# Input products of layer 0 as seven block products in place of eight, with their weights requested earlier

## What was changed

Each chunk, 1024 by 256, times the 256 tokens is taken as a 2 by 2 by 2 block product (contraction halves of 512, token halves of 128, feature halves of 128). It is computed with seven block products in place of eight. A block product is four matmuls of 128 by 128 with 128 moving columns. VectorE makes four sums of token blocks once (`XSUM`), and four sums of weight blocks for every chunk (`WSUM`), each 128 by 512. ScalarE copies four partial 128 by 128 blocks per chunk out of PSUM (`PART`), and VectorE makes the four output blocks from PSUM and these copies. The reciprocal of `ICN` now stands in VectorE's order behind the blocks of chunk 1. Chunks 2 to 5 have buffers of their own, requested as soon as `x` is loaded; chunks 6 and 7 go where chunks 0 and 1 were. Semaphore counts elsewhere follow from this.

```diff
+        blocks = Area(flat, 0, 6144)
+        XSUM = blocks(4, 4, P)
+        WSUM = blocks(2, 4, 4, P)
+        PART = WT[:, 0:4, :]
...
-        def stream(sp, src, n0, tile0, count):
...
-        def project_channels(pe, x, base, chunks, tile0):
...
-        def project_tokens(pe, x, base, chunks, tile0, by_head=False):
...
-        def copy_tiles(s, dst, tile0, iters):
...
         WOUT = [flat[:, 6144:8192], flat[:, 8192:10240], WB[:, 0, :], WB[:, 1, :]]
+        PAIR1, PAIR2, PAIR3 = [m.rearrange("p (k c) -> p k c", k=KT) for m in (
+            flat[:, 6144:10240], AR[:, 10240:14336], AR[:, 0:4096])]
...
+        def load_pair(sp, pair, buf, loaded):
+            for half in range(2):
+                ks = slice(4 * half, 4 * half + 4)
+                sp.dma_start(buf[:, ks, :], w_in[:, ks, pair * 512:pair * 512 + 512]).then_inc(loaded[half], 16)
+        def w_loaded(c, kh):
+            sem_ = ((s_wl[0], s_wr[0]), (s_wl[1], s_wr[1]), s_wo, s_wo, (s_lw, s_lg), (s_lw, s_lg),
+                    (s_wl[0], s_wr[0]), (s_wl[0], s_wr[0]))[c][kh]
+            return sem_, 32 if c >= 6 else 16
+        def sums(c, n):
+            return 2 * n if c == 0 else 4 + 4 * c + n
         def sp_mix0(sp):
             for t in range(TT):
                 sp.dma_start(X[:, t, :], a["x"][0][t * P:(t + 1) * P, :]).then_inc(s_x[t], 16)
-            stream(sp, w_in, 0, 0, 8)
+            load_chunk(sp, w_in, 0, 0)
+            sp.wait_ge(s_x[TT - 1], 16)
+            load_chunk(sp, w_in, 1, 1)
+            load_pair(sp, 1, PAIR1, s_wo)
+            load_pair(sp, 2, PAIR2, (s_lw, s_lg))
+            sp.wait_ge(s_pj, 7 * 1 + 5)
+            sp.wait_ge(s_ws, sums(1, 4))
+            load_pair(sp, 3, PAIR3, (s_wl[0], s_wr[0]))
...
+            sp.wait_ge(s_pj, 7 * 3 + 5)
+            sp.wait_ge(s_ws, sums(3, 4))
             for c in range(2):
                 sp.dma_start(WOUT[c].rearrange("p (k c) -> p k c", k=KT),
                              w_out[:, :, c * CB:(c + 1) * CB]).then_inc(s_wo[c], 16)
+            sp.wait_ge(s_pj, 7 * 7 + 5)
+            sp.wait_ge(s_ws, sums(7, 4))
             for c in range(2):
-                sp.wait_ge(s_pj, 2 * (8 + c) - 2)
                 load_chunk(sp, w_out, c, 2 + c)
+            sp.wait_ge(s_att, SCORES[1])
             moe[0]["prefetch"](sp)
             sp.wait_ge(s_cat, 4)
             moe[0]["load_expert"](sp, 1, 1)
-            sp.wait_ge(s_o, 2)
+            sp.wait_ge(s_att, HEADS[1])
...
+        S1, S2, S4, S3 = [XSUM[:, n, :, :] for n in range(4)]
+        def x_block(t, kh):
+            return xT[:, 4 * kh:4 * kh + 4, t * P:(t + 1) * P]
+        def w_block(c, kh, f):
+            if c < 2:
+                return chunk(c)[:, 4 * kh:4 * kh + 4, f * P:(f + 1) * P]
+            at = (c % 2) * CB + f * P
+            return (PAIR1, PAIR2, PAIR3)[c // 2 - 1][:, 4 * kh:4 * kh + 4, at:at + P]
+        def weight_sums(c):
+            return [WSUM[:, c % 2, n, :, :] for n in range(4)]
+        def region(c, n):
+            return PS[:, (0, 4, 0, 4, 0, 4, 4, 0)[c] + n, 0:P]
+        def out_block(c, t, f):
+            if c < 6:
+                return UQK[:, 2 * c + f, t * P:(t + 1) * P]
+            return V0[:, t, (c - 6) * CB + f * P:(c - 6) * CB + (f + 1) * P]
+        def pe_blocks(pe, c):
+            t1, t2, t4, t3 = weight_sums(c)
+            def product(x, w, n, start):
+                for k in range(4):
+                    sides = (w[:, k, :], x[:, k, :]) if c < 6 else (x[:, k, :], w[:, k, :])
+                    ins = nc.tensor.matmul(region(c, n), *sides, start=(start and k == 0), stop=(k == 3),
+                                           skip_group_check=True)
+                return ins
+            if c == 6:
+                pe.wait_ge(s_pe, 4 + 2 * 6)
+            elif c == 7:
+                pe.wait_ge(s_zm, 4)
+            pe.wait_ge(*w_loaded(c, 0))
+            product(x_block(0, 0), w_block(c, 0, 0), 0, True).then_inc(s_pj, 1)
+            pe.wait_ge(*w_loaded(c, 1))
+            product(x_block(0, 1), w_block(c, 1, 0), 1, True).then_inc(s_pj, 1)
+            pe.wait_ge(s_ws, sums(c, 1))
+            product(S1, t1, 2, True).then_inc(s_pj, 1)
+            pe.wait_ge(s_ws, sums(c, 2))
+            pe.wait_ge(s_part, 4 * c + 1)
+            product(S2, t2, 0, False).then_inc(s_pj, 1)
+            pe.wait_ge(s_ws, sums(c, 3))
+            pe.wait_ge(s_part, 4 * c + 2)
+            product(S4, w_block(c, 1, 1), 2, False).then_inc(s_pj, 1)
+            product(x_block(1, 1), t4, 3, True).then_inc(s_pj, 1)
+            pe.wait_ge(s_ws, sums(c, 4))
+            pe.wait_ge(s_part, 4 * c + 3)
+            product(S3, t3, 0, False).then_inc(s_pj, 1)
+        def act_part(s, c, n):
+            if n == 0:
+                if c:
+                    s.wait_ge(s_c0, 2 * c - 1)
+                s.wait_ge(s_pj, 7 * c + 1)
+            elif n == 1:
+                s.wait_ge(s_pe, 4 + 2 * c)
+                s.wait_ge(s_pj, 7 * c + 3)
+            elif n == 2:
+                s.wait_ge(s_pj, 7 * c + 4)
+            else:
+                s.wait_ge(s_pj, 7 * c + 7)
+            nc.scalar.copy(PART[:, n, :], region(c, (0, 2, 0, 0)[n])).then_inc(s_part, 1)
+        def dve_token_sum(v, link, n):
+            V = nc.vector
+            a, b, op = [(x_block(1, 0), x_block(1, 1), ALU.add), (S1, x_block(0, 0), ALU.subtract),
+                        (x_block(0, 1), S2, ALU.subtract), (x_block(0, 0), x_block(1, 0), ALU.subtract)][n]
+            if n in (1, 2):
+                v.wait_ge(s_ws, 2 * n - 1)
+            V.tensor_tensor(XSUM[:, n, :, :], a, b, op).then_inc(s_ws, 1)
+        def dve_weight_sum(v, c, n):
+            t1, t2, t4, t3 = weight_sums(c)
+            if n == 0:
+                v.wait_ge(*w_loaded(c, 0))
+            elif n == 1:
+                v.wait_ge(*w_loaded(c, 1))
+                v.wait_ge(s_ws, sums(c, 1))
+            elif n == 2:
+                v.wait_ge(s_ws, sums(c, 2))
+            a, b = [(w_block(c, 0, 1), w_block(c, 0, 0)), (w_block(c, 1, 1), t1), (t2, w_block(c, 1, 0)),
+                    (w_block(c, 1, 1), w_block(c, 0, 1))][n]
+            nc.vector.tensor_tensor(weight_sums(c)[n], a, b, ALU.subtract).then_inc(s_ws, 1)
+        def dve_block(v, c, t, f):
+            V = nc.vector
+            if (t, f) == (0, 0):
+                v.wait_ge(s_part, 4 * c + 1)
+                v.wait_ge(s_pj, 7 * c + 2)
+                V.tensor_tensor(out_block(c, t, f), region(c, 1), PART[:, 0, :], ALU.add).then_inc(s_c0, 1)
+            elif (t, f) == (0, 1):
+                v.wait_ge(s_part, 4 * c + 3)
+                v.wait_ge(s_pj, 7 * c + 5)
+                V.tensor_tensor(out_block(c, t, f), region(c, 2), PART[:, 2, :], ALU.add).then_inc(s_pe, 1)
+            elif (t, f) == (1, 0):
+                v.wait_ge(s_pj, 7 * c + 6)
+                v.wait_ge(s_part, 4 * c + 4)
+                V.tensor_tensor(out_block(c, t, f), PART[:, 3, :], region(c, 3), ALU.subtract).then_inc(s_c0, 1)
+            else:
+                v.wait_ge(s_pj, 7 * c + 7)
+                V.tensor_tensor(out_block(c, t, f), region(c, 0), PART[:, 1, :], ALU.add).then_inc(s_pe, 1)
         def pe_mix0(pe):
             pe.wait_ge(s_const, 1)
             busy(0, 6)
@@ -708,30 +796,33 @@
             pe_transpose(pe, 0, 1)
             busy(0, 2)
             pe.wait_ge(s_xT, 4)
-            project_channels(pe, xT, 0, 6, 0)
+            for c in range(6):
+                pe_blocks(pe, c)
...
             scores(0)
-            project_tokens(pe, xT, 6, 2, 12)
+            for c in range(6, 8):
+                pe_blocks(pe, c)
             scores(1)
             turn_weights(0)
...
-            s.wait_ge(s_xT, 4)
-            copy_tiles(s, UQK, 0, 3)
+            for c in range(6):
+                for n in range(4):
+                    act_part(s, c, n)
+            act_part(s, 6, 0)
...
+            act_part(s, 6, 1)
             nc.scalar.activation(BET[:, :, 0:P], ZM[:, :, 0:P], ACT.Sigmoid).then_inc(s_sig, 1)
+            act_part(s, 6, 2)
+            act_part(s, 6, 3)
             for n in range(4):
-                s.wait_ge(s_pj, 12 + n + 1)
-                nc.scalar.copy(V0[:, n % 2, (n // 2) * CB:(n // 2) * CB + CB], PS[:, 4 + n, 0:CB]).then_inc(s_pe, 1)
+                act_part(s, 7, n)
             turned(0)
...
-            v.wait_ge(s_const, 2)
-            nc.vector.reciprocal(ICN[:, :, :], ICN[:, :, :]).then_inc(s_l0c, 1)
-            for q in range(TT):
-                v.wait_ge(s_z, q + 1)
+            v.wait_ge(s_xT, 4)
+            for n in range(4):
+                dve_token_sum(v, link, n)
+                dve_weight_sum(v, 0, n)
...
+            for c in range(8):
+                if c == 6:
+                    masked(0)
+                elif c == 7:
+                    stick_weights(0)
+                dve_block(v, c, 0, 0)
+                if c < 7:
+                    for n in range(4):
+                        dve_weight_sum(v, c + 1, n)
```

(112 more changed lines are left out.)

## What the kernel has to compute

```python
def _even_mixer(x, w_in, pool_w, pool_scale, w_out):
    b, s, _ = x.shape
    hcat = x @ w_in
    u, q, k, v = jnp.split(hcat, [POOL_WIDTH, POOL_WIDTH + SB_WIDTH, POOL_WIDTH + 2 * SB_WIDTH], axis=-1)
    y_pool = _pool_mixer(u, pool_w, pool_scale)
    ...
    y_sb = _stick_breaking(to_heads(q), to_heads(k), to_heads(v))
    ...
    return jnp.concatenate([y_pool, y_sb], axis=-1) @ w_out
```

## Where the time went without the edit

| what | value |
|---|---|
| time, median of 3 (range) | 1314.84 us (1314.1 to 1316.3) |
| profiled execution: time, span | 1317.43 us, 1315.7 us |
| granted TensorE clock, mean | 0.997 of full speed |
| busy: PE, PE weight load | 1298.4 us (99%), 753.6 us (57%) |
| busy: DVE, ACT, POOL | 437.3 us, 262.0 us, 80.9 us |
| chain that ended last, by engine | PE 94%, DVE 3%, others 3% |

### One profiled run, no edit

How to read it: one execution, slowest core, us unless ns; L and a number is a source line. 1 busy time by engine, 2 the same in 40 slices (tenths; PEclk the granted TensorE clock), 3 DMA queues, 4 the chain that set the end, 5 groups by cost and what they waited for, 6 DMA issues and landing times.

```text
span 1315.7 us, 23435 instructions
## 1 busy us (share of the span) xinstructions
PE 1298.4 (99%) x9788; PEld 753.6 (57%) x9788; DVE 437.3 (33%) x960; ACT 262.0 (20%) x522; POOL 80.9 (6%) x125
## 2 busy tenths in 40 slices
PE   9999999999999999999999999999999999999997
PEld 8889444435534443549688998834444353444533
DVE  2145122222312222228664665422223132222313
ACT  1232211111111111113432330211111111111111
POOL 7302000000000000000002201100000000000001
PEclk9999999999999999999999999999999999999999
DMA  5698799999999999996542016799999999999995
GB/s 180 167 380 324 304 421 419 422 422 422 422 405 422 422 421 422 422 399 192 180 161 99 4 38 269 312 384 418 422 422 422 422 410 417 422 421 422 422 422 214
DMA packets 98823, 450.38 MB, mean 342 GB/s; under 512 B 16192, under 2 KB 45504, under 8 KB 49088
## 3 DMA queue, kind: packets, MB, share of 16 engines
q1 hardware_dynamic: 98752, 449.34, 85.0%
HBM read 448.26 MB, written 1.05 MB: 342 GB/s over the span
## 4 chain that ended last, share of the span: by engine, by line
PE 94%; DVE 3%; SPq 1%; DMA 1%; ACT 1%; issue 0%; POOL 0%; DVEq 0%; POOLq 0%
PE PS L1964 31%; PE PS L2006 17%; PE PS L2014 10%; PE PS L1935 7%; PE PS L538 4%; PE PS L500 3%; PE PS L1426 2%; PE PS L1451 2%; PE PS L1412 2%; PE PS L1978 2%; PE PS L1986 1%; PE PS L1605 1%; PE PS L1589 1%; PE PS L2021 1%; PE PS L2093 1%; DMA RING<-in_ab_w_out 1%
## 5 line engine op out<-in xcount | busy, mean ns | idle before, releaser
L2324 DVE TENSOR_TENSOR y_parts<-PS,y_parts 128x512 fp32r<-128x512 f32 x128 | 88.6, 692 | 216.7 <-ACT y_parts L2226 216.7
L2298 DVE SCALAR_TENSOR_TENSOR AR<-AR,PS 128x256 f32<-128x256 f32 x64 | 30.8, 481 | 380.5 <-ACT AR L2204 380.5
L2014 PE MATMUL PS<-y_parts,token_map 128*128 128x512 f32 x496 | 143.2, 415 | 0.0
L2014 PEld LDWEIGHTS PS<-y_parts,token_map 128*128 128x128 f32 x496 | 84.6, 188 | 61.3 <-issue 49.4
L2006 PE MATMUL PS<-AR 128*64 128x512 f32 x512 | 116.9, 598 | 0.0
L2006 PE MATMUL PS<-RING,AR 128*64 128x512 f32 x384 | 116.8, 598 | 0.0
L2226 ACT CAST y_parts<-PS 128x512 fp32r<-128x512 f32 x128 | 75.1, 586 | 171.9 <-PE PS L2006 171.9
L1964 PE MATMUL PS<-RING,xT 128*64 128x512 f32 x480 | 108.2, 592 | 0.4 <-issue 0.4
L1964 PE MATMUL PS<-AR,xT 128*64 128x512 f32 x480 | 108.2, 592 | 0.3 <-issue 0.3
L1964 PE MATMUL PS<-AR 128*64 128x512 f32 x480 | 108.1, 592 | 0.0
L1964 PE MATMUL PS<-RING,AR 128*64 128x512 f32 x480 | 108.1, 592 | 0.0
(11 more groups left out here) (332 smaller groups left out, 1548.1 us busy)
## 6 DMA issues: line engine op xcount, KB each, us to landing
RING<-in_moe_w_gate SPq DMA_DIRECT2D x64, 1024.0 KB, 11.3
RING<-in_moe_w_up SPq DMA_DIRECT2D x64, 1024.0 KB, 13.4
AR<-in_moe_w_gate SPq DMA_DIRECT2D x64, 1024.0 KB, 12.5
AR<-in_moe_w_up SPq DMA_DIRECT2D x64, 1024.0 KB, 14.5
AR<-in_moe_w_down SPq DMA_DIRECT2D x64, 1024.0 KB, 13.3
RING<-in_moe_w_down SPq DMA_DIRECT2D x48, 1024.0 KB, 14.1
GB<-in_moe_w_down SPq DMA_DIRECT2D x16, 1024.0 KB, 14.8
AR<-in_ab_w_in SPq DMA_DIRECT2D x16, 512.0 KB, 4.6
```

The costliest lines, as they stand in the source:

```text
L2014: ins = nc.tensor.matmul(PS[:, 2 * t + h, :], OHT[:, half, t, :], YS[:, n, h * 512:(h + 1) * 512], start=False, stop=True, skip_group_chec ...
L2298: nc.vector.scalar_tensor_tensor(out=HH[0:2 * B, :].rearrange("p (k j) -> p k j", k=FT), in0=by_row(SIL[0:2 * B, :]), scalar=GC[:, buf:buf ...
L2324: nc.vector.tensor_tensor(YS[:, 1, h * 512:(h + 1) * 512], PS[:, 5 + h, :], YS[:, 0, h * 512:(h + 1) * 512], ALU.subtract).then_inc(q["low ...
```

## Expected

TensorE was taken to bound the kernel where the change acts, its 128 matmuls running without a gap. Terms -2.9 - 0.5 + 0.5 + 4.2 + 1.5 = +2.8 us gave 1317.6 us, range 1312.5 to 1322.5 us.

## Timing with the edit

| | time, median (range) | profiled span | granted clock |
|---|---|---|---|
| before | 1315.01 us (1314.1 to 1316.3) | 1315.7 us | 0.997 |
| changed | 1328.22 us (1326.35 to 1331.09) | 1329.4 us | 0.991 |

The account below looks back on a forecast made before the run.

Parts of the forecast that it names:

- The products take 52.9 us, at 118 ns a record: TensorE's input products: 448 records at 118 ns take 52.9 us in place of 55.8 us, 2.9 us less.
- the prediction's counter case: Short matmuls at half of 218 ns, another 4 us less, reciprocal costing only 4.2 us: near 1312.0 us; faster 0.15.
- The reciprocal begins at 27.25 us: VectorE's reciprocal cannot begin before GpSimd's constants at 27.25 us and ends at 33.8 us; VectorE idles from 23.1 us.
- 4.2 us of waiting: TensorE's third product of chunk 3, from about 30.7 us, waits for the first weight sum at about 34.9 us.
- Another 1.5 us: Fifth product of chunk 3 waits 1.5 us: ScalarE's partial copy needs chunk 2's output blocks, behind the other sums.
- 0.5 us lost at the start, 0.5 us saved on the output weights: Chunk 0's fifth product waits about 0.5 us behind eight sums; earlier output weights save the 0.5 us load wait.
- Later chunks should keep their pace: Chunks after chunk 3, with the scores and the transposes, keep their pace; no time added.

## Review

### Why the prediction was wrong

The prediction was 1317.6 us, from 1312.5 to 1322.5 us, with "slower" the likeliest; the measured 1328.22 us lies outside. It named the right place and the right first cause, VectorE held back by the constants and the reciprocal. It gave TensorE's waits there 5.7 us (4.2 and 1.5); with the clock that they cost they came to 14.4 us (9.8 and 4.6). Two steps failed: the reciprocal's start, read from the kernel before, which made the wait too short, and the clock, which was put at nothing without a reason. With 8.8 us in place of the 4.2 us the sum would have given 1322.2 us, still inside the range; the clock's 4.6 us on top give 1326.8 us (estimates from these figures).

The main cause of the measured outcome is VectorE's wait for GpSimd's constants, with the reciprocal behind it, placed between chunks 1 and 2. VectorE idled 8.60 us and then worked 6.55 us, and the weight sums of chunk 3 came 8.80 us after TensorE wanted them. Without both, with GpSimd writing the finished table and nothing changed in TensorE's work, the kernel took 1313.49 us, 2.9 us less than before. With the wait alone it took 1321.38 us, 5.0 us more than before; with the reciprocal's work alone 1315.78 us, no different from before. (Each is compared with the kernel before on the same chip: 1316.34 us for the first two, 1315.78 us for the third.) By the start of the output product, the wait alone costs 7.4 us, the work alone 1.9 us, and both one behind the other 14.5 us. The two are worth more together because VectorE's slack can be spent only once, and because the clock is then low for longer: it costs 4.6 us with both, and 2.8 us with the wait alone. The late sums also meet GpSimd's pooling, which the reciprocal releases at the same moment: the four of chunk 3 took 4.84 us, where they took 2.86 us with the reciprocal's work alone.

Point by point:

- "The products take 52.9 us, at 118 ns a record": they ran at 112 ns, so 448 records are 50.0 us, against 55.6 us before by the starts of the matmuls. The saving was 5.6 us and not 2.9; the prediction's counter case, a record at half of 218 ns, was nearer. The 118 ns was busy time divided by records, over short groups of the expert stage in the kernel before. Busy time runs to the end of the last matmul of each group, which overlaps what follows. By the starts of two groups, the same shape kept the same pace there, 1.79 us for 16 records:

```profile
111.24 1.95 PE L2093 MATMUL PS<-xT,RING 128*128 128x128 f32 x16
113.03 1.90 PE L2087 MATMUL PS<-WR,xT 128*128 128x64 f32 x16
```

- "The reciprocal begins at 27.25 us": this is the first step that failed. The time was read from the kernel before, in which VectorE idled while GpSimd made the constants. The change itself slowed GpSimd: 14 selects went from 415 to 662 ns beside VectorE's sums, the constants came at 31.19 us, and the first sum of chunk 3 with them, 3.9 us later. The Trainium skill, page "SBUF — State Buffer", section "Who interferes with whom", says that a VectorE instruction with two SBUF inputs contends with a GpSimd instruction that reads SBUF, and not with one that only writes it. This trace agrees: the selects grew by 60%, the memsets stayed at 154 ns. Four operations that did not grow beside an idle VectorE (4.53 us) took 5.15 us where VectorE was at its sums, in the kernel without wait and reciprocal.
- "4.2 us of waiting": it was 8.80 us, 3.9 us of the difference for the later constants and the rest because TensorE, at 112 ns, came to the third product of chunk 3 at 29.7 us and not at 30.7 us, while the sum itself was ready 0.3 us sooner than reckoned.
- "Another 1.5 us" of waiting at the fifth product: 1.0 us in two waits, at the fourth and the fifth.
- The clock was not in the sum: this is the second step that failed. During the wait the granted clock fell to 0.50, the lower of its two levels (1.2 GHz of 2.4). It was back at 1.00 near 48 us, and 40 records took 9.0 us in place of 4.5. With the wait filled with idle matmuls the clock stayed at 1.00, yet the input products ended only 2.2 us earlier: VectorE was late anyhow, and half of the slow time was hidden behind it. By the Trainium skill, page "TensorE: Matmul & The Clock Gate", section "What's actually happening", the clock gate follows how busy TensorE has recently been; this trace agrees, with the fall in the idle stretch and the rise in the busy one.
- "0.5 us lost at the start, 0.5 us saved on the output weights": about 0.6 us and 0.8 us.
- "Later chunks should keep their pace": they did, though a sum beside GpSimd's pooling took up to 1.83 us; one wait of 0.3 us came at chunk 6.

In the trace the input products make 10.3 of 13.7 us: -5.6 (pace), +10.1 (waits 8.8, 0.2, 0.8 and 0.3), +4.6 (clock), +0.7 (the first three chunks and the start of the fourth), and 0.5 in gaps too small to be listed. Then -0.8 at the output product, +2.6 at the start of the second mixer and +1.6 in the recurrent core, 13.7 in all.

The +1.6 is within the spread: that stretch took 178.0 to 181.5 us in seven traces, with dips of the clock in different places. The +2.6 is not settled. Its waits of 0.9 and 1.2 us without a releaser stood at the same places in the changed kernel and in the three that differ from it on VectorE and GpSimd. They were absent in the kernel before, in that kernel with its loops unrolled, and in the changed kernel with 38 more matmuls. So neither a longer program nor the block products bring them by themselves; that it is where the instructions lie in TensorE's program is an inference and wasn't tried. A transfer of instructions stands ahead of the first wait, at the transposes with which this mixer begins (605.5 to 606 us). It doesn't settle it: the kernel before and the one with 38 more matmuls have one at the same transposes without a wait.

### What to carry to other kernels

When a change gives an idle engine a place in a chain, every wait that stood harmlessly in its order becomes a wait of that chain; look for the wait with the latest releaser, and take or move it first. Here the wait for the constants alone, 9.4 us of idle VectorE in that run, put the output product back by 7.4 us, and 6.5 us of work alone by 1.9 us: the work could start at once, and was done before the constants came. A ready time read from the trace before holds only if the change leaves the engine that sets it alone, and here VectorE's sums slowed GpSimd. A wait long enough to lose the clock has a second price, and belongs in the sum with it. And a pace is read from the starts of successive groups, not from busy time over records.

### What the runs showed of the hardware

- A float32 matmul of 128 by 128 with 128 moving columns ran at 112 ns a record, two records each, with a new stationary block every time. The same shape ran at the same pace in the expert stage, and 256 columns at 218 ns.
- VectorE's 128x512 sums of two SBUF inputs took 0.68 to 0.69 us beside an idle GpSimd, and between 0.68 and 2.26 us while it was pooling; it shows in the kernel with the reciprocal's work alone:

```profile
33.58 0.69 DVE L776 TENSOR_TENSOR RING<-AR,RING 128x512 f32<-128x512 f32 x1
34.31 2.26 DVE L776 TENSOR_TENSOR RING<-RING,AR 128x512 f32<-128x512 f32 x1
36.49 0.68 DVE L776 TENSOR_TENSOR RING<-AR 128x512 f32<-128x512 f32 x1
```

- A reciprocal of 1024 elements a partition took 6.55 us, five times a sum of that size (1.23 us in the kernel before), and slowed no GpSimd operation that ran beside it: four operations of 128x256 took 4.52 us there, 4.53 us beside an idle VectorE, and 5.15 us beside VectorE's sums.
- With the wait for the constants alone, an idle stretch of 3.2 us was followed by a fall of the granted clock to 0.50, after the matmuls had begun again at 32.6 us. They waited once more, for 1.5 us, and the clock was back at 1.00 by 41 us.
